# Computing the last block of the mLSTM inputs by a seven-product pair, with its tokens first

## The edit

`mu2` becomes the first partner of the pairs: the sequence is now `mu2, m0, ..., m14`, sixteen blocks in eight pairs, and neither `mu2` nor `m14` is projected plainly any more. Since a pair gives tokens on the partitions, the block of `mu2` lands in scratch (`by_tokens`) and is transposed by four PE transposes at step 5. VectorE's order in front of the pairs is new: the first two weight sums and the input sums stand ahead of the last copies of "up". ScalarE's two first copies of pair 0 stand between the norm and gate work. The convolution, the squares of the dilated keys, the router scaling, the sums for the output projection and the read-back of X (now in four parts) have other places.

```diff
-CONV_AT = {3: 2, 5: 0, 7: 1, 9: 3, 11: 4}
+CONV_AT = {7: 2, 9: 0, 11: 1, 13: 3, 14: 4}
+DILATED_AFTER = {..., (7, "p6"): 27, (7, "p5"): 28}
+SEQ = ["mu2"] + [f"m{j}" for j in range(N_SEQ)]
-N_PAIR = N_SEQ // 2
+N_PAIR = len(SEQ) // 2
-AFTER_SUMS = "A1"
+AFTER_SUMS = "A2"
+        def by_tokens(t, c, n):
+            if c >= U_TOK:
+                return scr[:, 2048 + t * CH + c - U_TOK:2048 + t * CH + c - U_TOK + n]
+            return PR[:, t, c:c + n]
...
 # GpSimd
-                pool.wait_ge(*ready(f"c12_{N_PAIR - 1}", l))
-                pool.dma_start(X[:, :, :], x_dram if l else a["x_t"]).then_inc(x_back, 16)
+                for q, name in ((1, "p6"), (2, "w"), (0, "p5"), (3, "c12")):
+                    pool.wait_ge(*ready(f"{name}_{N_PAIR - 1}", l))
+                    pool.dma_start(X[:, 4 * q:4 * q + 4, :], ...).then_inc(x_back[q], 16)
...
 # TensorE
                 pe.wait_ge(*after("xn_n", l))
-                project_u(2, l)
...
+                    if at == 5:
+                        for n in ("c11", "p5", "c21", "c12"):
+                            pe.wait_ge(*copied(f"{n}_0", l))
+                        pe.wait_ge(*freed("mt", l))
+                        for b in range(2):
+                            for t in range(NT):
+                                last = pe.transpose(bank("mt")[:, ...], by_tokens(t, U_TOK + b * P, P), ident)
+                        last.then_inc(*made("mt"))
...
-                for j in range(2 * N_PAIR, N_SEQ):
-                    for t in range(NT):
-                        main(j, t)
-                        step(NT * j + t - 1)
...
 # VectorE, ahead of the pairs; its order is now
+                dve.wait_ge(*ready("mu0", l))
+                weight_sum(0, 0)
+                weight_sum(1, 0)
+                keep_u(1)
+                (XN times rstd_b, two halves)
+                (the four input sums a_sum)
+                (the copies of up02, up03, up12, up13)
                 (the rotation of the MLA queries)
-                dve.wait_ge(*ready("mu0", l))
-                weight_sum(0, 0)
                 dve.wait_ge(*after("a_sq", l))
                 own.did(dve.tensor_reduce(ss_a[:, 0, :, :], ...))
                 dve.tensor_reduce(ss_a[:, 1, :, :], ...).then_inc(*signal("a_ss"))
-                weight_sum(1, 0)
                 dve.wait_ge(*after("a_std", l))
                 (two instructions on rstd_a, then the queries and the keys times it: a_n)
...
-                    if at in (7, 11):
-                        squares_of(at // 4 - 1)
-                    if at == 11:
+                    if at in (7, 15):
+                        squares_of(at // 8)
+                    if at == 15:
...
+                        if u == N_PAIR - 1 and name in ("w", "p5", "c21"):
+                            a_sums(("w", "p5", "c21").index(name) + 1, 0)
...
 # ScalarE
                 act.activation(PR[:, :, DV:DV + W_D], k_mla, ACT.Square).then_inc(*signal("a_sq"))
+                evict("p1", 0)
                 act.wait_ge(*after("a_ss", l))
...
-                (the copies of mu2)
                 (gate rows: Abs, Exp)
+                evict("c11", 0)
                 (gate rows: Ln)
...
+                    if at == 5:
+                        act.wait_ge(*ready("mt", l))
+                        (two copies of mt to u_raw)
```

More of the change, by code:

```diff
@@ L72 @@
 C_PR = MO + W_M
+U_TOK = C_PR
 CH = 256
@@ L108 @@
 STEP_AFTER = {"p6": 0, "w": 1, "p5": 2, "c12": 3}
-DILATED_AFTER = {(5, "p6"): 20, (5, "w"): 21, (5, "c21"): 22, (6, "p1"): 23, (6, "c11"): 24, (6, "p5"): 25, (6, "c12"): 26}
-N_PAIR = N_SEQ // 2
+DILATED_AFTER = {(5, "p6"): 20, (5, "w"): 21, (5, "c21"): 22, (6, "p1"): 23, (6, "c11"): 24, (6, "p5"): 25, (6, "c12"): 26,
+                 (7, "p6"): 27, (7, "p5"): 28}
+SEQ = ["mu2"] + [f"m{j}" for j in range(N_SEQ)]
+N_PAIR = len(SEQ) // 2
 HK = KT // 2
@@ L214, in plan_banks @@
             b.once(f"up{t}{j}", [4, 5, 6, 7, 2, 3, 4, 5][4 * t + j])
-    b.once("mu2", 2)
     for d in range(2):
@@ L225, in plan_banks @@
                 plan_step(b, at)
-    for j in range(2 * N_PAIR, N_SEQ):
-        b.once(f"m{j}", N_PAIR % 2)
-        for t in range(NT):
-            plan_step(b, NT * j + t - 1)
     plan_queries_keys(b, 0)
@@ L291, in plan_step @@
 def plan_step(b, at):
+    if at == 5:
+        b.once("mt", 3)
     if at in MLA_AT:
@@ L374 @@
 LAST_READER.update({f"B{u}": f"bc21_{u}" for u in range(N_BPAIR)})
-LAST_READER.update({f"m{j}": f"{('c21', 'c12')[j % 2]}_{j // 2}" for j in range(2 * N_PAIR)})
+LAST_READER.update({name: f"{('c21', 'c12')[j % 2]}_{j // 2}" for j, name in enumerate(SEQ)})
 LAST_READER.update({f"{n}{j}_{i}": f"{n}_{i}" for n in ("g0", "u0", "g1", "u1") for j in range(2) for i in range(NE // 2)})
@@ L537, in build @@
         halves_in = {f"{n}{j}": sem(f"halves_in_{n}{j}") for n in ("g0", "u0", "g1", "u1", "dn0", "dn1") for j in range(2)}
-        x_out, x_back = sem("x_out"), sem("x_back")
+        x_out, x_back = sem("x_out"), [sem(f"x_back{q}") for q in range(4)]
         x_first, c0_first = sem("x_first"), sem("c0_first")
@@ L620, in w_of @@
         def w_of(j):
-            return slot(f"m{j}").rearrange("p (k c) -> p k c", k=KT)
+            return slot(SEQ[j]).rearrange("p (k c) -> p k c", k=KT)
         y_sum = probf[:, 0:4 * HB * P].rearrange("p (n k s) -> p n k s", n=4, k=HB)
@@ L841, in _ @@
                 load_maxima(1)
-                pool.wait_ge(*ready(f"c12_{N_PAIR - 1}", l))
                 if l:
                     pool.wait_ge(x_out, 16 * l)
-                pool.dma_start(X[:, :, :], x_dram if l else a["x_t"]).then_inc(x_back, 16)
+                for q, name in ((1, "p6"), (2, "w"), (0, "p5"), (3, "c12")):
+                    pool.wait_ge(*ready(f"{name}_{N_PAIR - 1}", l))
+                    pool.dma_start(X[:, 4 * q:4 * q + 4, :], (x_dram if l else a["x_t"])[:, 4 * q:4 * q + 4, :]).then_inc(x_back[q], 16)
                 for h in range(2, H_M):
@@ L848, in _ @@
                     load_maxima(h)
-            pool.wait_ge(x_back, 16 * DEPTH)
+            for q in range(4):
+                pool.wait_ge(x_back[q], 16 * DEPTH)
             pool.wait_ge(bias_out, 32 + 16 * (DEPTH - 1))
@@ L1124, in _ @@
                     last.then_inc(*made(f"rows{d}"))
[L1126 to L1129, removed]
                 def product(name, u):
@@ L1140, in product @@
                         for j in range(2):
-                            pe.wait_ge(*loaded(f"m{2 * u + j}", l))
+                            pe.wait_ge(*loaded(SEQ[2 * u + j], l))
                     if name in ("p6", "w", "c21"):
@@ L1163, in step @@
                         last.then_inc(*made("gcols"))
+                    if at == 5:
[4 more added lines that the diff above has]
+                            for t in range(NT):
+                                last = pe.transpose(bank("mt")[:, b * S + t * P:b * S + (t + 1) * P], by_tokens(t, U_TOK + b * P, P), ident)
+                        last.then_inc(*made("mt"))
                     if at in MLA_AT:
@@ L1197, in _ @@
                                 pe.wait_ge(*after("v_ones", l))
-                                for u2 in range((N_SEQ - 6) // 2, (N_SEQ - 3) // 2):
+                                for u2 in range((N_SEQ - 5) // 2, (N_SEQ - 2) // 2 + 1):
                                     for n2 in ("c11", "p5", "c21", "c12"):
@@ L1492, in of @@
             def of(j):
+                j -= 1
+                if j < 0:
+                    return [(0, U_TOK, CH)]
                 if N_SEQ - 6 <= j < N_SEQ - 3:
@@ L1582, in convolve @@
                     dve.wait_ge(*loaded("mw", l))
+                    dve.wait_ge(*copied("mt", l))
                 own.wait()
@@ L1700, in _ @@
                                             rt[:, 4 + n, :, :].unsqueeze(2).to_broadcast([P, NT, H_A, HALF])))
[L1702 to L1729, removed]
                 def weight_sum(n, u):
@@ L1735, in weight_sum @@
                         for j in (2 * u, 2 * u + 1):
-                            dve.wait_ge(*loaded(f"m{j}", l))
+                            dve.wait_ge(*loaded(SEQ[j], l))
                         if u:
@@ L1748, in weight_sum @@
                         dve.tensor_tensor(wa[:, HK:KT, :], wa[:, HK:KT, :], w_sum[:, 1], ALU.subtract).then_inc(*signal("w_sums"))
+                dve.wait_ge(*ready("mu0", l))
+                weight_sum(0, 0)
+                weight_sum(1, 0)
+                keep_u(1)
+                for h in range(2):
+                    x = XN[:, h * HK:(h + 1) * HK, :]
+                    ins = dve.tensor_tensor(x, x, rstd_b[:, 0:S].unsqueeze(1).to_broadcast([P, HK, S]), ALU.mult)
+                    if h == 0:
+                        own.did(ins)
+                    else:
+                        ins.then_inc(*signal("xn_n"))
+                own.wait()
+                dve.wait_ge(*after("xn_n", l))
+                if l:
+                    dve.wait_ge(x_out, 16 * l)
```

(102 more changed lines are left out.)

## The program it belongs to

```python
for l in range(2):
    xn = rms_norm(x, norm_mix[l])
    c_q, c_kv, k_rope, dq, dk, dv, mu, mv, mo, mg = jnp.split(xn @ w_in[l], split_at, axis=-1)
    y_mla = mla_mixer(c_q, c_kv, k_rope, ...)     # 8 heads, q and k normalised and roped
    y_dil = dilated_mixer(dq, dk, dv, ...)        # 12 heads of 64
    y_ml = mlstm_mixer(mu, mv, mo, mg, ...)       # mu goes through a 5-tap convolution, then q and k
    x = x + jnp.concatenate([y_mla, y_dil, y_ml], axis=-1) @ w_out[l]
    x = x + hier_moe(rms_norm(x, norm_ffn[l]), ...)
```

## Baseline

| what | value |
|---|---|
| median of 3 runs | 1826.38 us (1825.75 to 1829.45) |
| profiled execution, its own time | 1824.27 us |
| profiled execution, span | 1822.4 us |
| PE busy | 1812.1 us, 99% of the span |
| DVE busy | 737.3 us, 40% |
| ACT busy | 314.0 us, 17% |
| chain that ended last | PE 97%, DMA 2% |
| granted TensorE clock | 1.00 of full speed |

### One profiled run, no edit

The page is one execution under the profiler, slowest core; times in us unless marked ns, Lnnn a source line. Parts: engine busy times, 40 slices in busy tenths (PEclk is TensorE's granted clock), DMA queues, the critical chain, the costliest instruction groups (busy, mean ns, idle before and its releaser), DMA issues.

```text
span 1822.4 us, 28277 instructions
## 1 busy us (share of the span) xinstructions
PE 1812.1 (99%) x12238; PEld 1372.5 (75%) x12238; DVE 737.3 (40%) x1531; ACT 314.0 (17%) x846; POOL 13.9 (1%) x27
## 2 busy tenths in 40 slices
PE   9999999999999999999999999999999999999999
PEld 8788888899765667656597888878996666666665
DVE  3477665676202122021235675656771021221123
ACT  3123222211101111011021231222121111110010
POOL 1000000000000000000000000000000000000000
PEclk9999999999999999999999999999999999999999
DMA  9433343447999999999884343443579999999997
GB/s 378 167 144 131 158 168 135 172 151 294 378 425 424 429 425 428 426 427 422 357 340 157 126 184 111 162 184 124 206 293 380 422 424 426 428 427 427 427 420 297
DMA packets 51150, 546.90 MB, mean 300 GB/s; under 512 B 5840, under 2 KB 6224, under 8 KB 13776
## 3 DMA queue, kind: packets, MB, share of 16 engines
q1 hardware_dynamic: 48528, 531.47, 71.2%
q0 software_dynamic: 2496, 13.57, 2.0%
HBM read 540.78 MB, written 4.24 MB: 299 GB/s over the span
## 4 chain that ended last, share of the span: by engine, by line
PE 97%; DMA 2%; DVE 0%; SPq 0%; issue 0%; ACT 0%; DVEq 0%
PE ps L855 94%; DMA ring<-in_moe_w_down 2%; PE ps L909 1%; PE ps L1328 0%; PE ps L925 0%; DMA ring<-in_w_lat 0%; PE ps L917 0%; PE ps L1387 0%; PE ps L1215 0%; PE ps L1008 0%; DVE ring L1924 0%; SPq L753 0%; PE ps L1123 0%; PE ps L1096 0%; PE ps L1162 0%
## 5 line engine op out<-in xcount | busy, mean ns | idle before, releaser
L855 PE MATMUL ps<-ring,scr 128*64 128x256 f32 (+2 forms) x3488 | 624.7, 423 | 0.4 <-DMA ring<-in_moe_w_down 0.3
L855 PEld LDWEIGHTS ps<-ring,scr 128*64 128x64 f32 (+1 forms) x3488 | 336.8, 138 | 213.2 <-issue 119.7
L855 PE MATMUL ps<-ring,XN 128*128 128x256 f32 (+2 forms) x1184 | 242.8, 361 | 2.0 <-DMA ring<-in_w_lat 2.0
L855 PEld LDWEIGHTS ps<-ring,XN 128*128 128x128 f32 x1184 | 210.6, 190 | 23.0 <-DMA ring<-in_w_lat 2.5
L855 PE MATMUL ps<-ring,X 128*128 128x256 f32 x896 | 200.6, 379 | 0.0
L855 PE MATMUL ps<-XN,ring 128*128 128x128 f32 (+1 forms) x1312 | 195.8, 306 | 0.0
L855 PEld LDWEIGHTS ps<-XN,ring 128*128 128x128 f32 x1312 | 180.2, 191 | 12.7 <-issue 3.1
L855 PEld LDWEIGHTS ps<-ring,X 128*128 128x128 f32 x896 | 169.6, 190 | 22.7
L855 PE MATMUL ps<-PR,scr 128*64 128x256 f32 (+2 forms) x704 | 173.8, 402 | 0.0
L2199 DVE TENSOR_TENSOR v_mla<-scr,ps 128x256 f32<-128x256 f32 x32 | 13.5, 422 | 390.5 <-PE ps L855 390.5
L855 PE MATMUL ps<-BIAS,scr 128*64 128x256 f32 (+1 forms) x576 | 149.4, 416 | 0.0
(11 more groups left out here) (278 smaller groups left out, 1457.8 us busy)
## 6 DMA issues: line engine op xcount, KB each, us to landing
ring<-in_moe_w_gate SPq DMA_DIRECT2D x38, 2048.0 KB, 20.3
ring<-in_w_main SPq DMA_DIRECT2D x36, 2048.0 KB, 9.5
ring<-in_moe_w_down SPq DMA_DIRECT2D x32, 2048.0 KB, 22.2
ring<-in_moe_w_up SPq DMA_DIRECT2D x30, 2048.0 KB, 17.5
ring<-in_w_out_a SPq DMA_DIRECT2D x16, 1280.0 KB, 5.6
PR<-in_moe_w_up SPq DMA_DIRECT2D x10, 2048.0 KB, 16.5
XN<-in_moe_w_down SPq DMA_DIRECT2D x10, 2048.0 KB, 19.2
ring<-in_moe_w_up SPq DMA_DIRECT2D x20, 1024.0 KB, 21.7
```

Source lines behind the costliest of these rows:

```text
L855: return pe.matmul(o, lhsT, rhs, start=start, stop=stop, skip_group_check=True)
```

## Measured

Slower: a run takes 0.52% more time than it did.

| what | before | after |
|---|---|---|
| median | 1827.96 us (1825.75 to 1829.75, 5 runs) | 1837.52 us (1834.96 to 1838.27, 5 runs) |
| profiled execution, span | 1822.4 us | 1833.2 us |
| PE busy | 1812.1 us | 1811.9 us |
| DVE busy | 737.3 us | 757.7 us |
| granted TensorE clock | 1.00 | 0.996 |

The ratio is 1.0052 (95% interval 1.0041 to 1.0063): the changed kernel is 9.6 us slower by the medians, 10.8 us by the spans of the profiled executions. The interval lies above 1 throughout, so the loss is clear of the noise, though it is only half a per cent. All five executions of the changed kernel show a mean granted clock of 0.995 or 0.996. A span runs from the first to the last instruction.

A forecast was written before the change was run, and what follows sets the result against it. TensorE was taken to bound the stretch, its rows following without idle time. Matmuls saved (-6 us over both layers) and waits before w (+12 us) summed to +6 us: 1832.5 us, between 1828 and 1838.

The forecast's parts named there:

- The matmuls: Eighth pair: seven products (24.2 us) and four transposes (0.4 us) replace mu2 and m14, 13.8 us each; 3.0 us saved per layer.
- The wait: First pair, before w: TensorE is ready at 91.3 us, VectorE lets w start at 97.3; about 6 us per layer.
- The other side: VectorE's chain before w is shorter, ScalarE's squares and root coming sooner behind the rotation: no wait, 1820.5 us; faster: chance 0.06.
- The clock: Behind the wait: a TensorE slowed after its pause could add some us; not in the sum.
- The other new places: Other moved work looks covered, with a few tenths of slack in the fourth and fifth pair and at the last.

## Review

### Why the prediction was right, and where its sum was short

The change brings the blocks mu2 and m14 into an eighth seven-product pair. Forecast were 6 us more, 1832.5 us with a range from 1828 to 1838; measured were 9.6 us more, 1837.52 us, just inside the range. Of the 5.0 us between 1832.5 and 1837.52, 1.6 are the kernel before itself, whose median is 1826.38 us over three runs and 1827.96 us over five. The other 3.6 belong to the step called short below. The range held because it was wide on the long side, not because that step had been sized.

The main cause of the measured loss: in the first pair of each layer TensorE waits 5.78 us for VectorE before the product w, and the pause brings its clock down from 2.4 to 1.2 GHz, so that w and p5 take 1.8 and 2.9 us longer. That is 11.6 us of waits and 4.7 us of slow clock, against about 5.5 us saved. With the waits taken away by another order on VectorE, and the pairs left as the change has them, the kernel took 1818.44 us against 1827.8 us for the kernel before, measured beside it. With VectorE's order left and the waits filled with spare matmuls it took 1832.9 us, and w and p5 took 7.17 us in both layers.

Point by point:

- The matmuls. Forecast was that two plain blocks of 13.8 us make room for seven products of 3.45 us and four transposes, 3.0 us a layer. In the kernel without the pause, the stretch from the "up" products to the output projection is 252.82 us in both layers against 255.59 us before: 2.8 us. Right to 0.2 us a layer.
- The wait. Forecast was that the plain mu2 had covered VectorE's work, and that w, ready to start at 91.3 us, would start at 97.3 us, because the addition of p6 and the change of its weight block stand behind the MLA norms in VectorE's program. In layer 0 it started at 97.85 us in an execution that runs 0.55 us late, and it waited 5.78 us in both layers. The steps between hold too: with the 0.55 us taken off, the rotation of the queries began at 81.75 us (forecast 81.6) and the MLA norms ended at 94.7 us (forecast 94.6). Right, in place and size. With only the weight change moved away the wait shrank to 3.66 us and VectorE's addition of p6 ended it.
- The other side. The way to a faster kernel was that ScalarE's squares and root would come sooner. They didn't: the squares began 0.04 us behind the rotation, as in the kernel before, and VectorE waited 2.92 us for them and 0.39 us for the root.
- The clock. This is the step that was short. The prediction named a TensorE slowed after its pause as something that "could add some us" and left it out of the sum; its opening rule, that the time moves by matmuls removed and by waits put in, has no place for it. It was a part of it in both layers: the granted clock was 0.50 when w began, and w and p5 took 8.91 and 9.95 us instead of 7.07. The row to watch is the clock of the window behind the wait, and it can't be read from the kernel before, which has no pause there. With 4.7 us for it the forecast of +6 becomes +10.7 us, against +10.8 us by the spans of the profiled executions and +9.6 us by the medians.
- The other new places (convolution, squares, read-back of X in four parts, sums for the output projection). Forecast as covered; in the kernel without the pause at most 0.2 us a layer is left for all of them together. Right.

The Trainium skill, in "TensorE: Matmul & The Clock Gate", section "Terms", puts the penalty of the gate at the throttled time times one minus the ratio, half of it at half rate. This case's trace agrees for the slow time that falls on matmuls: read from windows of two us, the slow time behind the wait is 2.0 + 1.6 = 3.6 us in layer 0 and 2.0 + 2.0 + 1.8 = 5.8 us in layer 1, and half of that, 1.8 and 2.9 us, is what w and p5 took over 7.07 us. The clock was low in the wait as well, for about 3.2 us in layer 0 and 1.0 us in layer 1 (mean 0.73 over 5.9 us and 0.91 over 5.8 us), and that part cost nothing.

### What to carry to other kernels

When matmuls are taken away in front of a product that needs another engine's result, simulate that engine's program in its own order up to the result, from the rows: work that the matmuls had covered turns into a wait, here 5.8 us for 3.0 us saved. Price such a wait with the clock that it costs behind it, and look there at the clock and the instruction count, since busy time hides it. And before giving up the change, look for what in the chain is there by program order alone: here one 2.28 us instruction could go into idle time 30 us earlier and one of 0.41 us into a short wait, and a loss of 9.6 us became a gain of 5.6 us by the spans, 9.4 us by the medians.

### What the runs showed of the hardware that was not expected

The same pause cost different amounts. In the changed kernel TensorE stood idle for 5.78 us in both layers, and w and p5 lost 1.84 and 2.88 us. With only one weight change moved ahead the pause was 3.66 us in both layers, and they lost 1.76 and 2.66 us. The shorter pause was cheaper in clock by only 0.1 and 0.2 us: what it saved was the waiting.

The windows show where the difference between the layers comes from. The table takes from them for how long the granted clock was 0.50, in the pause and behind it:

| pause | low in the pause | low behind it, on matmuls | lost by w and p5 |
|---|---|---|---|
| 5.78 us, layer 0 | 3.2 us | 3.6 us | 1.84 us |
| 5.78 us, layer 1 | 1.0 us | 5.8 us | 2.88 us |
| 3.66 us, layer 0 | 0 | 3.4 us | 1.76 us |
| 3.66 us, layer 1 | 1.6 us | 5.3 us | 2.66 us |

The loss is half of the third column each time. The earlier the clock falls within the pause, the more of the low time passes where it costs nothing: both pauses of 5.78 us have 6.8 us of low clock in all. What decides when the clock falls isn't shown.

In layer 0 the granted clock averaged 1.00 over the 3.8 us window around the 3.66 us pause, and 0.55 in the two microseconds behind it, so a pause can look harmless in its own window.

Spare matmuls on a tile of ones kept the clock up: 52 instructions in 5.97 us, granted clock 1.00 during and after them.
